# Decode difference values multiplied in two four-page steps around the new rows' product

### Which function is being tuned?

```python
def diff_mixer(q1, q2, k1, k2, v, lam, lam_init, subln_g, tab_diff):
    ...
        s1 = jnp.einsum('bqhd,bkhd->bhqk', q1b, k1).astype(jnp.float32) * scale + bias
        s2 = jnp.einsum('bqhd,bkhd->bhqk', q2b, k2).astype(jnp.float32) * scale + bias
        a = masked_softmax(s1, mask) - lam * masked_softmax(s2, mask)
        return jnp.einsum('bhqk,bkhd->bqhd', a.astype(v.dtype), v)
    ...
    o = rmsnorm(o, subln_g) * (1.0 - lam_init)
```

### What was edited?

The step of eight pages becomes two steps of four pages, with the new rows' step between them, so a pair has one step more. The matmuls and their operands are the same. The new rows' product no longer closes the sum; page 7 does. The load of the next new rows' values waits for the new rows' product, and VectorE's read of the sum waits for all eight pages.

```diff
--- before.py
+++ after.py
@@ -77,7 +77,7 @@
 DE_SEMS = ("begun", "begun_pe", "new_in", "new_v_in", "dv_n_in", "dv_read", "dv_in0", "dv_in1", "dv_in2", "dv_in3",
     "dv_in4", "dv_in5", "dv_in6", "dv_in7", "zeroed", "q_turned", "qb_ready", "qdb_ready", "turned", "few_mm",
     "few_read", "scores_mm", "scored", "copied_act", "copied_dve", "max_ready", "probs", "coef_ready", "pg_mm",
-    "pg_copied", "imp_mm", "imp_read", "nsa_mm", "diff_mm", "nsa_read", "diff_read", "o_sq", "o_root", "nsa_out",
+    "pg_copied", "imp_mm", "imp_read", "nsa_mm", "diff_n_mm", "nsa_read", "diff_read", "o_sq", "o_root", "nsa_out",
     "diff_out", "nsa_stored", "diff_stored", "sel_read", "dve_step")
 FI_SEMS = ("consts_in", "h_in0", "h_in1", "h_in2", "h_in3", "h_in4", "sample_in0", "sample_in1", "w_in0", "w_in1",
     "wo_hi", "wo_lo", "w_hi", "w_split", "merged", "normed", "turned", "t_hi", "t_lo", "o_done", "up_done",
@@ -2081,7 +2081,7 @@
 
 CMP_STEPS = (("cmp", 0, 0), ("sel_n", 0, 0), ("win_n", 0, 0))
 VALUE_STEPS = (("p_sel", 0, 0), ("p_sel", 1, 0), ("p_few", 0, 0), ("p_win", 0, 0))
-DIFF_STEPS = (("p_dif", 0, 0), ("p_dif_n", 0, 0))
+DIFF_STEPS = (("p_dif", 0, 0), ("p_dif_n", 0, 0), ("p_dif", 1, 0))
 KEYS_FIRST = 2
 
 
@@ -2170,7 +2170,7 @@
         copied = {"act": s.sem("copied_act"), "dve": s.sem("copied_dve")}
         max_ready, probs, coef_ready = s.sem("max_ready"), s.sem("probs"), s.sem("coef_ready")
         pg_mm, pg_copied, imp_mm, imp_read = s.sem("pg_mm"), s.sem("pg_copied"), s.sem("imp_mm"), s.sem("imp_read")
-        nsa_mm, diff_mm, nsa_read, diff_read = s.sem("nsa_mm"), s.sem("diff_mm"), s.sem("nsa_read"), s.sem("diff_read")
+        nsa_mm, diff_n_mm, nsa_read, diff_read = s.sem("nsa_mm"), s.sem("diff_n_mm"), s.sem("nsa_read"), s.sem("diff_read")
         o_sq, o_root, nsa_out, diff_out = s.sem("o_sq"), s.sem("o_root"), s.sem("nsa_out"), s.sem("diff_out")
         nsa_stored, diff_stored, sel_read = s.sem("nsa_stored"), s.sem("diff_stored"), s.sem("sel_read")
         step_sem = s.sem("dve_step")
@@ -2208,7 +2208,7 @@
         NSA_AT = {AT[i, "p_win", 0, 0] + 4: i for i in pairs}
         Q_STEP = {AT[i - 1, "p_win", 0, 0] + 14: i for i in range(1, PAIRS)}
         QB_AT = after(Q_STEP, 1)
-        DIFF_AT = {AT[i, "p_dif_n", 0, 0] + (16 if i + 1 < PAIRS else 4): i for i in pairs}
+        DIFF_AT = {AT[i, "p_dif", 1, 0] + (16 if i + 1 < PAIRS else 4): i for i in pairs}
         ROOT_AT, DIFF_END = after(DIFF_AT, 2), after(DIFF_AT, 4)
         TAIL = max(DIFF_END) + 1
 
@@ -2259,7 +2259,7 @@
 
             def load_dv_new(i):
                 if i:
-                    sp.wait_ge(diff_mm, i)
+                    sp.wait_ge(diff_n_mm, i)
                 new = slice(2 * DEC_T * i, 2 * DEC_T * (i + 1))
                 sp.dma_start(dv_n, d["diff_s"][new, 1024:2048].rearrange("(b t) e -> t b e", b=2)).then_inc(dv_n_in, 16)
 
@@ -2394,9 +2394,11 @@
                         ins = pe.matmul(bank[rows, 2 * P + ROWS * b:2 * P + ROWS * (b + 1)], s_cmp[:], cm[:, 0, rows],
                                         start=True, stop=True)
                 elif kind == "p_dif":
-                    pe.wait_ge(coef_ready, 5 * i + 5)
-                    for x in range(N_PAGES):
-                        ins = pe.matmul(bank[:, 64 * x:64 * (x + 1)], s_dif[:, P * x:P * (x + 1)], cd[:], start=True, stop=True)
+                    if k == 0:
+                        pe.wait_ge(coef_ready, 5 * i + 5)
+                    for x in range(4):
+                        page = 4 * k + x
+                        ins = pe.matmul(bank[:, 64 * x:64 * (x + 1)], s_dif[:, P * page:P * (page + 1)], cd[:], start=True, stop=True)
                 else:
                     ins = pe.matmul(bank[VALUE_ROWS, 0:64], s_dif[:, PAST:NCOL], cd[:], start=True, stop=True)
                 ins.then_inc(turned, 1)
@@ -2467,15 +2469,17 @@
                                 ins = pe.matmul(ps_n[o:o + 32, 0:P], tile[rows, P * x + o:P * x + o + 32],
                                                 v[:, P * gp:P * (gp + 1)], start=False, stop=False)
                 elif kind == "p_dif":
-                    if i:
+                    if i and k == 0:
                         pe.wait_ge(diff_read, i)
-                    for x in range(N_PAGES):
-                        pe.wait_ge(dv_in[x], 32 * i + 32)
+                    for x in range(4):
+                        page = 4 * k + x
+                        pe.wait_ge(dv_in[page], 32 * i + 32)
                         for b in range(2):
                             for half in range(2):
                                 o = 64 * b + 32 * half
                                 ins = pe.matmul(ps_d[o:o + 32, :], tile[:, 64 * x + 32 * b:64 * x + 32 * b + 32],
-                                                dv[:, b, x, CW * half:CW * (half + 1)], start=x == 0, stop=False)
+                                                dv[:, b, page, CW * half:CW * (half + 1)],
+                                                start=page == 0, stop=page == N_PAGES - 1)
                         ins.then_inc(dv_read, 1)
                 else:
                     pe.wait_ge(dv_n_in, 16 * i + 16)
@@ -2484,8 +2488,8 @@
                         for half in range(2):
                             o = 64 * b + 32 * half
                             ins = pe.matmul(ps_d[o:o + 32, :], tile[VALUE_ROWS, 32 * b:32 * b + 32],
-                                            dv_n[:, b, CW * half:CW * (half + 1)], start=False, stop=True)
-                    ins.then_inc(diff_mm, 1)
+                                            dv_n[:, b, CW * half:CW * (half + 1)], start=False, stop=False)
+                    ins.then_inc(diff_n_mm, 1)
 
             def turn_queries(i):
                 pe.wait_ge(q_in, 32 * i + 32)
@@ -2718,7 +2722,7 @@
                     dve.wait_ge(nsa_out, i + 1)
                 if g in DIFF_AT:
                     i = DIFF_AT[g]
-                    dve.wait_ge(diff_mm, i + 1)
+                    dve.wait_ge(dv_read, N_PAGES * (i + 1))
                     step(nc.vector.tensor_tensor(part[:], ps_d[:], con[:, C_DIFF:C_DIFF + CW], ALU.mult))
                     nc.vector.nop().then_inc(diff_read, 1)
                     if i + 1 == PAIRS:
```

### Where does the old version spend its time?

The page is one execution under the profiler, slowest core; times in us unless marked ns, Lnnn a source line. Parts: engine busy times, 40 slices in busy tenths (PEclk is TensorE's granted clock), DMA queues, the critical chain, the costliest instruction groups (busy, mean ns, idle before and its releaser), DMA issues. The chain is left out here.

```text
span 1579.5 us, 31804 instructions
## 1 busy us (share of the span) xinstructions
PE 1504.6 (95%) x12648; PEld 1259.9 (80%) x12648; DVE 845.3 (54%) x1823; ACT 603.4 (38%) x1171; POOL 184.1 (12%) x269
## 2 busy tenths in 40 slices
PE   7999999999999989898988899999999999999998
PEld 5778888777899967665656666757689999999998
DVE  4866541323899849876775354535464432244322
ACT  5323211223555548676673233324333321133210
POOL 1001000000545000174421000000000000000000
PEclk9999999999999989999998999989899999999999
DMA  7635368554434176335325999997533344334221
GB/s 207 194 140 170 129 235 314 182 132 115 119 101 125 37 219 186 93 116 137 103 74 175 386 378 369 350 356 257 197 92 107 118 122 124 115 115 123 80 80 57
DMA packets 186010, 265.79 MB, mean 168 GB/s; under 512 B 36381, under 2 KB 117725, under 8 KB 185766
## 3 DMA queue, kind: packets, MB, share of 16 engines
q1 hardware_dynamic: 174930, 227.27, 44.2%
q0 software_dynamic: 6016, 25.34, 5.4%
q10 hardware_dynamic: 4948, 11.62, 2.0%
HBM read 241.11 MB, written 42.60 MB: 180 GB/s over the span
## 5 line engine op out<-in xcount | busy, mean ns | idle before, releaser
L779 PE MATMUL pj_ps<-all_hi,pj_xh 128*128 128x512 f32 x480 | 192.1, 400 | 0.3 <-DVE all_lo L651 0.3
L781 PE MATMUL pj_ps<-all_hi,pj_xl 128*128 128x512 f32 x480 | 189.9, 396 | 0.0
L780 PE MATMUL pj_ps<-all_lo,pj_xh 128*128 128x512 f32 x480 | 189.8, 395 | 0.0
L3231 PE MATMUL fi_ps<-fi_th,fi_wh 128*128 128x272 f32 x512 | 147.6, 288 | 1.7 <-DVE fi_tl L2988 1.7
L3232 PE MATMUL fi_ps<-fi_fl,fi_wh 128*128 128x272 f32 x512 | 148.5, 290 | 0.0
L3233 PE MATMUL fi_ps<-fi_th,fi_wl 128*128 128x272 f32 x512 | 148.3, 290 | 0.0
L3231 PE MATMUL fi_ps<-fi_fh,fi_wh 128*128 128x272 f32 x512 | 147.8, 289 | 0.0
L3233 PE MATMUL fi_ps<-fi_fh,fi_wl 128*128 128x272 f32 x512 | 147.6, 288 | 0.0
L3232 PE MATMUL fi_ps<-fi_tl,fi_wh 128*128 128x272 f32 x512 | 147.2, 287 | 0.0
L2546 ACT ACTIVATE de_slot<-de_ps_t 128x512 f32<-128x512 f32 (+5 forms) x124 | 62.8, 513 | 171.0 <-PE de_ps_t L2380 87.7
L2656 DVE COPY de_slot<-de_ps_t 128x512 f32<-128x512 f32 (+4 forms) x112 | 68.8, 623 | 105.9 <-PE de_ps_t L2380 61.0
(11 more groups left out here) (414 smaller groups left out, 3307.7 us busy)
## 6 DMA issues: line engine op xcount, KB each, us to landing
de_dv<-in_cache_diff SPq DMA_DIRECT2D x64, 512.0 KB, 10.1
all_big<-in_w_in SPq DMA_DIRECT2D x14, 2048.0 KB, 10.6
de_dk<-in_cache_diff SPq DMA_DIRECT2D x48, 512.0 KB, 9.4
all_big<-in_cache_nsa SPq DMA_DIRECT2D x64, 256.0 KB, 6.0
all_big<-in_w_up SPq DMA_DIRECT2D x16, 1024.0 KB, 5.5
all_big<-in_w_down SPq DMA_DIRECT2D x16, 1024.0 KB, 5.6
all_dk<-in_cache_diff SPq DMA_DIRECT2D x16, 512.0 KB, 8.0
all_win<-in_cache_win SPq DMA_DIRECT2D x32, 256.0 KB, 7.1
```

What stands on the lines that cost most here:

```text
L779: pe.matmul(ps[:, t, :], xh[:, k, xk], wh[:, u, k, :], start=k == 0, stop=False)
L780: pe.matmul(ps[:, t, :], xh[:, k, xk], wl[:, u, k, :], start=False, stop=False)
L781: return pe.matmul(ps[:, t, :], xl[:, k, xk], wh[:, u, k, :], start=False, stop=k == KT - 1)
L3231: pe.matmul(o, hi[:, k, :], a_hi[:, k, tok], start=k == 0, stop=False)
```

### How fast was the old version?

| | |
|---|---|
| median of 3 runs | 1582.24 us |
| lowest and highest run | 1574.03 and 1583.41 us |
| span of the profiled execution | 1579.5 us |
| TensorE busy | 1504.6 us (95%) |
| VectorE, ScalarE busy | 845.3 us (54%), 603.4 us (38%) |
| HBM read and written over the span | 180 GB/s |

### Faster or slower?

The kernel needs nearly the same time, 0.41% more.

The changed kernel takes 1586.93 us (median of 19 runs, 1580.87 to 1591.64), the kernel before 1580.55 us (19 runs, 1574.03 to 1586.67). The ratio is 1.0041, 95% interval 1.0026 to 1.0055: slower by 4 to 9 us, within 1%, and about three times the 2 us that were forecast.

What follows compares the result with a forecast made beforehand. The prediction took decode to be bound by TensorE and the loads together. It summed +2 us at the end, -0.5 within and +0.5 for loads to about 2 us, giving 1584 us, range 1576 to 1590.

Steps and rivals of the forecast that it cites:

- the 2 us that were forecast: Whole kernel: slower by about 2 us, summed from +2 at the end, -0.5 within and +0.5 for loads.
- decode is held by TensorE and the loads together: Around the first value step, TensorE is busy 23.09 of 24 us and the DMA engines 0.99 of the time.
- the matmuls and bytes stay: In decode, neither the matmuls nor the bytes moved would change.
- The extra copies were taken to cost nothing: The new second copy per pair falls on engines with room, so it costs nothing.
- the split gives 0 to 1 us: Splitting the 7.07 us block of eight pages on TensorE gains 0 to 1 us over three pairs.
- value pages 4 to 7 are freed about 3 us later: Twelve following loads take 7.68 us to issue, so page 4 is already free at its turn: costs 0 to 1 us.
- the last pair pays 2 us: Last pair's list shifts three places; two pieces of work no longer fill the coefficients' latency, so its end moves about 2 us.
- The strongest way to the other side: Shifted steps meet the loads better, the 10.3 us of key-page waits shrink, time falls to 1576 us; faster by over 1%: 0.03.

### Why was the prediction right about the range and too small by a factor of three?

**The main cause.** The decode stage works through its eight samples in four pairs, 0 to 3, each with a list of steps that TensorE takes two at a time; the difference steps of pair 0 stand in pair 1's list. The change makes three steps of two, and so moves the rest of pair 1 by one place of that two-step walk, in which two steps are turned and then two earlier ones multiplied. With the eight pages left whole and only the places moved, by a small extra step, the kernel took 1.0038 of the time before (1.0016 to 1.0059), against 1.0041 for the change. At the new places pair 1's window product, the last product of its window rows' values, is done 1.8 us later after the pair's start, the next pair's selection loads that wait for it are issued at 42.3 us in place of 40.4, and the DMA share falls from 0.97 to 0.64 for 3 us. Where the loads run at 369 GB/s, this is not made up: the key pages behind come late, TensorE waits for them twice (1.03 and 2.92 us) in place of once (2.09), and pair 1 takes 68.4 us in place of 63.4, where the whole profiled execution became 5.4 us longer. With six of those selection loads issued before the window product the changed kernel took 0.9974 (0.9956 to 0.9991) and the unchanged one 0.9971 (0.9949 to 0.9992): most of the cost of the change is gone, and these intervals leave room for a rest of up to about 0.003 (an estimate).

Of those 5 us, 2.4 are waits of TensorE (5.4 us in the changed kernel, 3.0 in the one before), and about 1.7 are its clock: summed over slices of 1 us, one minus the granted clock gives 3.4 us for the changed pair 1 and 1.7 for the one before (an estimate). The kernel before has one spell at the low clock in it, the changed one two. The second stands behind the wait of 2.92 us, where the granted clock was 0.54 for 3 us; behind the wait of 2.09 us in the kernel before it was 1.00 (in these rows the last three figures are the granted clock, the DMA share and GB/s):

```profile
976.00:979.00 3.00, 3.00 (x27) 2.14 (x25) 0.69 (x1) 0.46 (x1) 0.00 (x0) 0.54 1.04 397
```

```profile
970.00:973.00 3.00, 2.91 (x44) 2.38 (x48) 0.87 (x2) 1.19 (x2) 0.00 (x0) 1.00 1.02 372
```

The length of the wait does not decide this. Behind a wait of 2.04 us for a key page in pair 2 of the changed kernel the clock was 0.50 (first row below), and behind one of 2.83 us in pair 1 of the unchanged kernel with early loads it was 1.00 (second row):

```profile
1044.00:1047.00 3.00, 3.00 (x28) 2.17 (x24) 0.82 (x2) 0.60 (x1) 0.00 (x0) 0.50 1.05 394
```

```profile
975.73:978.73 3.00, 3.00 (x48) 2.46 (x48) 0.97 (x2) 1.20 (x2) 0.00 (x0) 1.00 1.06 399
```

The Trainium skill, "TensorE: Matmul & The Clock Gate", section "HAM oscillation — how this bites in real kernels", describes a kernel in which each wait for a transfer throttles the engine, so that the tile behind it starts cold. The waits of 2.92 and 2.04 us here agree with it, with 0.54 and 0.50 behind them; those of 2.09 and 2.83 us, with 1.00 behind them, do not.

**Point by point.**

- That decode is held by TensorE and the loads together: right, and the reason why a late load costs.
- That the matmuls and bytes stay: right (1507.7 us busy against 1504.6; 12648 matmuls in both). The extra copies were taken to cost nothing. TensorE's waits for copies into the slots rose in the profile, from 3.9 us (1.8 + 1.7 + 0.4) to 5.9 (5.0 + 0.9). They come with the moved places, and one of them, of 0.88 us, stands on the way to pair 1's window product and so makes the loads late. By themselves they do not make the loss: they were still there in the changed kernel with the early loads, which was faster than the kernel before.
- That the split gives 0 to 1 us: no gain is seen. With a small unused step added, which puts the later steps back to their old places, the split kernel had ratios of 1.0014 (0.9995 to 1.0032) and 1.0002 (0.9983 to 1.0020), no difference that these intervals show.
- That value pages 4 to 7 are freed about 3 us later and this costs 0 to 1 us: no cost is seen, the low end of that range. The gap ahead of page 4 is 2.0 us, and the twelve value loads were issued in 7.28 us, where they took 7.68.
- That the last pair pays 2 us, because the second selection product and the few-rows turn would no longer fill the time between the last key product and the wait for the difference coefficients: not borne out. The wait went from 1.3 to 1.4 us. The 1.95 us that were named for the work in that time are the two selection products alone. The time itself was taken as fixed, and it shrank. ScalarE's exponentials of the difference scores, which the coefficients need, began 2.7 us after the last key product had ended in the kernel before (at 1096.47), behind a copy and a table load, and 1.2 us after it in the changed one (1103.39), where that copy is VectorE's and the table was loaded earlier:

```profile
1099.21 1.15 ACT L2539 ACTIVATE de_s_dif<-de_s_dif,de_nm 128x1028 f32<-128x1028 f32 x1
...
1104.54 1.15 ACT L2543 ACTIVATE de_s_dif<-de_s_dif,de_nm 128x1028 f32<-128x1028 f32 x1 [0.36 <-DVE de_nm L2583]
```

From the wait's end to the finish stage it took 17.6 us (1124.33 - 1106.70) in place of 16.8 (1118.15 - 1101.38), and the whole last stretch grew by 0.2 us. That 0.2 is not a clean difference: 27 us into its last stretch the kernel before has a spell at the low clock that the changed one lacks, worth about 1.7 us (an estimate from the granted clock).

```profile
1068.59:1071.59 3.00, 3.00 (x27) 2.25 (x26) 2.14 (x10) 1.08 (x3) 0.00 (x0) 0.51 0.11 23
```

- The step that failed: the moved places were reckoned for the last pair only. The same one-place move in pair 1, and what waits for its window product, was not looked at. It is the term that is missing from the sum, 5.0 us in the trace.
- The strongest way to the other side, that the moved steps would meet the loads better, named the right mechanism with the wrong sign: the waits for key pages went from 10.3 to 11.1 us.

The time, 1586.93 us, lies in the range of 1576 to 1590, and within 1%, as forecast with 0.93. The forecast of +2 us was small beside the measured 4 to 9. It had the right sign by luck: all of the +2 was the last pair's, which the profile does not bear out, and the loss came from pair 1, which had no term in the sum. The range held it because it was wide, 14 us, and not because the cause was seen.

**What stays open.** With the split kept and the later steps put back to their old places the total was near that of before, but pair 1 still took 67.9 and 68.8 us, and the last pair 73.0 in place of 76.6, at a clock of 1.00 in place of 0.93. The selection loads behind pair 1 were issued late as well, at 42.3 us, through a low clock ahead of the window product. So that the split itself costs pair 1 something, by way of the clock, is not excluded. And with the early loads pair 2 of the changed kernel took 67.5 us, that of the unchanged one 64.1. The places and the loads account for most of the loss in the total and for that of pair 1 in the changed kernel; which pair pays in the other kernels hangs also on where the clock falls, and what decides that is not shown.

### What carries over to other kernels?

Where a list of steps is walked two at a time, count what an inserted step does to everything behind it, not only to its neighbours: one step more or less changes what shares a round, and with it when buffers come free. Look for the loads that wait for a product of the moved part, and compare the time from the start of the period to their issue; where DMA is full, an issue that comes 2 us late is paid. Make a load wait for the last reader of its own buffer and not for a later product: here that gave 0.9971 and 0.9974 of the time before, where no way of splitting the step showed a gain.

### What did the runs show that was not expected?

- A neutral filler, a turn and copy of 4 rows whose result nobody reads, made the kernel slower by 0.38% (0.16 to 0.59) through what it moved, and in one execution pairs 1 and 2 exchanged their lengths (67.3 and 65.0 us, from 63.4 and 68.3) when it stood in one list only.
- The granted clock differs after nearly the same wait: behind 0.91 us for a copy it was 1.00 in pair 1 of the kernel before and 0.51 in its last pair, and behind 0.90 us in pair 1 of the split kernel at the old places it was 0.50.
- A spell at the low clock needs no wait just before it: in pair 1 of the kernel before the clock was 0.50 from 962.91 to 965.91 us, and the last wait of TensorE that the trace shows had ended at 935.93. From 959.65 to 961.6 us it had turned the next queries, in tiles of 8x8.
- The stretches of pairs 1 and 2 come in two groups: 63.4 to 65.6 us at a mean clock of 0.97, and 67.3 to 68.8 us at 0.92 to 0.95. Each of the first group lost about 1.7 us to the low clock, each of the second 3.4 to 5.2 (estimates from the granted clock of slices of 1 us). Single waits do not part them so: a stretch of 64.1 us holds a wait of 2.83 us, and one of 67.4 us none above 2.04.
